# The own states of an S5 scan on GpSimd, one position at a time, in place of local rounds on VectorE and additions on two engines

### What is the reference?

```python
def s5_branch(u, h0_re, h0_im, ...):
    abar_re, abar_im, bbar_re, bbar_im = s5_discretise(a_re, a_im, log_dt, b_re, b_im)
    bu_re = jnp.einsum('blgc,gpc->blgp', ug, bbar_re)
    bu_im = jnp.einsum('blgc,gpc->blgp', ug, bbar_im)
    ...
    acum_re, acum_im, bcum_re, bcum_im = lax.associative_scan(
        complex_affine_combine, (a_seq_re, a_seq_im, bu_re, bu_im), axis=1)
    h_re = acum_re * h0r - acum_im * h0i + bcum_re
    h_im = acum_re * h0i + acum_im * h0r + bcum_im
    y = (jnp.einsum('blgp,gcp->blgc', h_re, c_re) - jnp.einsum('blgp,gcp->blgc', h_im, c_im))
```

### What was edited?

The local rounds, the entry states, both engines' additions and `a_low` are gone. GpSimd makes all 68 own positions one after the other, first the 4 of the decode sequence and then the 64 of the prompt. Each position takes three operations, by a table `coef` of the four signed factors, which four operations fill once. `mask_p` is loaded further ahead on GpSimd's queue, and DVE waits for it at step 39 (together with `sel_p`) instead of in the rest. `s_scan` alone now says that the states are ready. Some small decode buffers (`in_st`) move to where the entry states lay.

```diff
-LOCAL_STEPS = (34, 35, 36, 38, 39, 40)
-LOCAL_EACH = (1, 1, 1, 1, 1, 2)
-MIX_STEP = 43
-MIX_POOL = 4
-SCAN = 8
...
-    h_prod = in_pow("h_prod", [P, 2, 2, STILES])
+    h_prod, coef = (in_pow(n, [P, 2, 2, STILES]) for n in ("h_prod", "coef"))
...
-    in_st = Area(o_pow, o_pow + 1792)
+    in_st = Area(o_ws, o_ws + 2048)
...
-        step(eng, eng.tensor_copy(a_low[:, :, own, :], pw[:, e, :, :, P - 1 - SCAN:P - 1]))
...
             pool.dma_start(sel_p[:, :, :, :], a["sel_p"]).then_inc(s_stage, 16)
+            pool.dma_start(mask_p[:, :], a["mask_p"]).then_inc(s_stage, 16)
...
+            def next_state(x, t):
+
+                step(pool, pool.tensor_tensor(h_prod[:, :, :, :], x.unsqueeze(1).broadcast_to([P, 2, 2, STILES]),
+                                              coef[:, :, :, :], ALU.mult))
+                step(pool, pool.tensor_tensor(h_t[:, :, :], h_prod[:, :, 0, :], h_prod[:, :, 1, :], ALU.add))
+                step(pool, pool.tensor_tensor(hs[:, :, :, t], h_t[:, :, :], hs[:, :, :, t], ALU.add))
...
-            complex_by(hs[:, :, :, OWN_P], h_0[:, :, :], a_bar[:, :, :], hs[:, :, :, OWN_P])
-            for t in range(OWN_P + 1, OWN):
-                complex_by(hs[:, :, :, t], hs[:, :, :, t - 1], a_bar[:, :, :], hs[:, :, :, t])
-
-            pool.wait_ge(s_loc, 1)
-            own = hs[:, :, :, 0:OWN_P].rearrange("p c s (b j) -> p c s b j", j=SCAN)
-            step(pool, pool.tensor_copy(h_in[:, :, :, 0], h_run[:, :, :]))
-            for b in range(1, SCAN):
-                complex_by(h_in[:, :, :, b], h_in[:, :, :, b - 1], a_low[:, :, :, 0], own[:, :, :, b - 1, SCAN - 1])
-            pool.sem_inc(s_hcar, 1)
-
-            pool.wait_ge(s_cq, 1)
-            for j in range(MIX_POOL):
...
+            step.also(pool.tensor_copy(coef[:, 0, 0, :], a_bar[:, 0, :]))
+            step.also(pool.tensor_copy(coef[:, 1, 1, :], a_bar[:, 0, :]))
+            step.also(pool.tensor_copy(coef[:, 1, 0, :], a_bar[:, 1, :]))
+            step(pool, pool.tensor_scalar(coef[:, 0, 1, :], a_bar[:, 1, :], -1.0, None, ALU.mult))
+            for x, t in [(h_0[:, :, :], OWN_P)] + [(hs[:, :, :, t - 1], t) for t in range(OWN_P + 1, OWN)]:
+                next_state(x, t)
+            for x, t in [(h_run[:, :, :], 0)] + [(hs[:, :, :, t - 1], t) for t in range(1, OWN_P)]:
+                next_state(x, t)
             pool.sem_inc(s_scan, 1)
...
-            pool.wait_ge(s_mix, 1)
-            pool.dma_start(mask_p[:, :], a["mask_p"]).then_inc(s_stage, 16)
...
-                if g == 0:
-                    act.wait_ge(s_loc, 1)
...
                 pe.wait_ge(s_scan, 1)
-                pe.wait_ge(s_mix, 1)
...
-            def local_states(j):
...
-            def add_entry_states(j):
...
-                    eng.wait_ge(s_stage, 16)
+                    eng.wait_ge(s_stage, 32)
...
-                    if pr == 0:
-                        eng.wait_ge(s_stage, 32)
```

More of the change, by code:

```diff
@@ L243, in build @@
     w_sum = rest("w_sum", [P, 2, STILES, 2, BLOCKS])
-    h_in = at("h_in", [P, 2, STILES, SCAN], F32, o_ws)
     bf_row = rest("bf_row", [P, HEADS])
@@ L268, in build @@
     decay = in_s("decay", [P, PAGE])
-    a_low = in_s("a_low", [P, 2, STILES, SCAN])
     tot_past = in_s("tot_past", [P, 2])
@@ L316, in build @@
     cum_s = in_w("cum_s", [HEADS, ROWS])
-    h_loc = at("h_loc", [P, 2, 2, STILES, SCAN], F32, o_w)
-    h_mix = at("h_mix", [P, 2, STILES, SCAN], F32, o_hs_end)
-    h_mix_v = at("h_mix_v", [P, 2, STILES, SCAN], F32, o_bs)
     bu_sb = at("bu_sb", [P, 2, 2, 4, OWN], F32, o_v1)
@@ L563, in build @@
     s_ssum, s_ssev = sem("tile_squares_summed"), sem("square_sums_copied")
-    s_loc, s_hcar, s_mix = sem("local_states_ready"), sem("states_in_blocks"), sem("late_positions_ready")
     s_vecs, s_buc = sem("column_vectors_landed"), sem("bu_copied")
@@ L1775, in q_normed @@
                 eng.sem_inc(s_qn, 1)
-            def local_states(j):
[L1780 to L1793, removed]
-            def add_entry_states(j):
-                a_j = [a_low[:, c, :, SCAN - 1 - j].unsqueeze(1).unsqueeze(3).broadcast_to([P, 2, STILES, SCAN])
-                       for c in range(2)]
-                h_j = hs[:, :, :, 0:OWN_P].rearrange("p c s (b j) -> p c s b j", j=SCAN)[:, :, :, :, j]
-                dve(eng, eng.tensor_tensor(h_mix_v[:, :, :, :], h_in[:, :, :, :], a_j[0], ALU.mult))
-                dve(eng, eng.tensor_tensor(h_j, h_j, h_mix_v[:, :, :, :], ALU.add))
-                dve(eng, eng.tensor_tensor(h_mix_v[:, :, :, :], h_in[:, :, :, :], a_j[1], ALU.mult))
-                dve.also(eng.tensor_tensor(h_j[:, 0, :, :], h_j[:, 0, :, :], h_mix_v[:, 1, :, :], ALU.subtract))
-                dve.also(eng.tensor_tensor(h_j[:, 1, :, :], h_j[:, 1, :, :], h_mix_v[:, 0, :, :], ALU.add))
-                dve.settle(eng)
             for m in range(N_WIN * UW):
@@ L1837, in _ @@
                     eng.sem_inc(s_pwe, 1)
[L1838 to L1841, removed]
-                    for j in range(1 + sum(LOCAL_EACH[:r]), 1 + sum(LOCAL_EACH[:r + 1])):
-                        local_states(j)
-                    if r == len(LOCAL_STEPS) - 1:
-                        eng.sem_inc(s_loc, 1)
-                if 0 <= m - MIX_STEP < SCAN - MIX_POOL:
-                    if m == MIX_STEP:
-                        eng.wait_ge(s_hcar, 1)
-                    add_entry_states(MIX_POOL + m - MIX_STEP)
-                    if m - MIX_STEP == SCAN - MIX_POOL - 1:
-                        eng.sem_inc(s_mix, 1)
                 if m == TOT_STEP:
```

### What did one profiled run look like?

How to read it: one execution, slowest core, us unless ns; L and a number is a source line. 1 busy time by engine, 2 the same in 40 slices (tenths; PEclk the granted TensorE clock), 3 DMA queues, 4 the chain that set the end, 5 groups by cost and what they waited for, 6 DMA issues and landing times.

```text
span 1104.5 us, 15949 instructions; the slowest of 8 cores (1095.9 to 1104.5 us)
## 1 busy us (share of the span) xinstructions
PE 1028.7 (93%) x6196; PEld 698.6 (63%) x6196; DVE 839.0 (76%) x1073; ACT 606.4 (55%) x737; POOL 241.6 (22%) x374
## 2 busy tenths in 40 slices
PE   5999999999989897799888998999999999999998
PEld 4799999999877676455554554544444444444444
DVE  5987778645998699565655998888778778877876
ACT  5513344233443334454774776877767666766665
POOL 2584440566200795122220000000000000000000
PEclk9999999999999998899989999999999999999999
DMA  9422140223655456998999999999999999999996
GB/s 273 136 76 77 58 134 20 78 77 119 208 192 174 163 201 158 320 309 286 298 296 329 310 333 329 325 335 325 332 333 327 334 327 327 327 332 331 333 323 232
DMA packets 75451, 270.63 MB, mean 245 GB/s; under 512 B 10140, under 2 KB 10308, under 8 KB 74540
## 3 DMA queue, kind: packets, MB, share of 16 engines
q1 hardware_dynamic: 68976, 251.12, 69.6%
q0 software_dynamic: 5248, 18.22, 5.4%
q10 hardware_dynamic: 1152, 0.28, 0.1%
HBM read 268.40 MB, written 1.18 MB: 244 GB/s over the span
## 4 chain that ended last, share of the span: by engine, by line
PE 44%; DMA 31%; DVE 16%; ACT 5%; issue 3%; SPq 1%; POOL 0%; DVEq 0%; POOLq 0%; ACTq 0%
PE ps L468 19%; DMA w_raw<-w_up 15%; DMA w_raw<-w_down 8%; DVE w_lo L444 8%; PE ps L458 7%; PE ps L454 6%; PE ps L455 5%; ACT w_hi L436 4%; DMA w_raw<-w_gate 3%; DMA x_raw<-x_t 2%; DMA page<-cache_v,idx 1%; PE ps L1195 1%; DMA w_raw<-w_out 1%; PE ps L1364 1%; PE ps L1209 1%
## 5 line engine op out<-in xcount | busy, mean ns | idle before, releaser
L444 DVE TENSOR_TENSOR w_lo<-w_raw,w_hi 128x1024 fp32r<-128x1024 f32 x464 | 572.1, 1244 | 223.8 <-ACT w_hi L436 217.7
L436 ACT ACTIVATE w_hi<-w_raw 128x1024 fp32r<-128x1024 f32 x464 | 489.3, 1059 | 446.8 <-PE ps L468 143.2
L468 PE MATMUL ps<-xn_hi,w_hi 128*128 128x258 f32 x768 | 163.1, 294 | 2.0 <-DVE stage L1752 1.9
L468 PE MATMUL ps<-xn_lo,w_hi 128*128 128x258 f32 x768 | 158.1, 288 | 0.1
L454 PE MATMUL ps<-w_hi,x_hi 128*68 128x512 f32 x352 | 140.3, 399 | 4.1 <-ACT w_hi L436 3.5
L455 PE MATMUL ps<-w_hi,x_lo 128*68 128x512 f32 x352 | 138.5, 394 | 0.0
L468 PEld LDWEIGHTS ps<-xn_hi,w_hi 128*128 128x128 f32 x768 | 123.3, 195 | 6.5 <-DVE stage L1752 2.5
L468 PEld LDWEIGHTS ps<-xn_lo,w_hi 128*128 128x128 f32 x768 | 121.9, 194 | 0.6 <-DVE xn_lo L1666 0.3
L458 PE MATMUL ps<-w_lo,x_hi 128*68 128x512 f32 x352 | 115.8, 410 | 6.2 <-DVE w_lo L444 1.9
L468 PE MATMUL ps<-xn_hi,w_lo 128*128 128x258 f32 x768 | 102.5, 287 | 5.1 <-DVE w_lo L444 5.1
L468 PEld LDWEIGHTS ps<-xn_hi,w_lo 128*128 128x128 f32 x768 | 97.7, 192 | 5.9 <-DVE w_lo L444 5.5
(11 more groups left out here) (405 smaller groups left out, 1315.5 us busy)
## 6 DMA issues: line engine op xcount, KB each, us to landing
w_raw<-w_up SPq DMA_DIRECT2D x176, 512.0 KB, 12.7
w_raw<-w_down SPq DMA_DIRECT2D x88, 512.0 KB, 12.8
w_raw<-w_gate SPq DMA_DIRECT2D x64, 512.0 KB, 6.9
w_raw<-w_kvu SPq DMA_DIRECT2D x48, 512.0 KB, 4.2
w_raw<-w_out SPq DMA_DIRECT2D x32, 512.0 KB, 9.1
w_raw<-w_q SPq DMA_DIRECT2D x16, 512.0 KB, 4.9
w_raw<-w_br_ssm SPq DMA_DIRECT2D x16, 512.0 KB, 10.1
w_raw<-w_br_att SPq DMA_DIRECT2D x16, 512.0 KB, 6.7
```

The costliest lines, as they stand in the source:

```text
L436: act.activation(w_hi[hi_slot[n]][:, :], w_raw[s][:, :], ACT.Copy).then_inc(s_hi, 1)
L444: eng.tensor_tensor(w_lo[s][:, :], w_raw[s][:, :], w_hi[hi_slot[n]][:, :].bitcast(F32), ALU.subtract)\
L468: mm = pe.matmul(ps[:, bank + half, 0:HT], w[:, kt * P:(kt + 1) * P], x[:, s * KW + kt, half * HT:(half + 1) * HT], start=first, stop=last ...
```

### How fast was the old version?

| | us |
|---|---|
| median of 3 runs | 1109.03 |
| lowest, highest | 1107.33, 1114.68 |
| the profiled execution's own time | 1106.32 |
| its span, core 1, the slowest | 1104.5 |
| the cores' spans | 1095.9 to 1104.5 |
| PE busy in the span | 1028.7 (93%) |
| DVE busy | 839.0 (76%) |
| ACT busy | 606.4 (55%) |
| POOL busy | 241.6 (22%) |
| DMA moved | 270.63 MB, mean 245 GB/s |
| mean granted clock, core 1 | 0.983 |

### What was predicted before the run?

Before 435 us DVE holding up PE was taken as the bound, behind it DMA. 17 us off the window less 3 for the page wait gives 14 off the profiled 1106.3: 1092, or 1094 for the median, range 1085 to 1112.

### Faster or slower?

New time over old: 0.9921, so faster.

The changed kernel takes 1100.37 us (median of 7 runs, 1099.63 to 1102.64) against 1109.03 us before: ratio 0.9921, 95% interval 0.9906 to 0.9936, so 8.7 us (0.8%) faster. The forecast was 1094 in a range of 1085 to 1112. The profiled execution took 1100.29 us with a span of 1098.1 us on core 1, where before it was 1106.32 and 1104.5. On every chip some executions show one die at a lower granted clock and a longer time; they are left out, which leaves only two times of e6, and of e8's profile only cores 2, 3, 6 and 7.

The account below looks back on a forecast made before the run.

Parts of the forecast that it names:

- The window: PE's window products end at 418 instead of 435 us: 12.7 us of waits and 4.3 of clock, together 17.
- The q wait stays: PE's 2.8 us wait for the normed q remains, as q's norm has the same work on DVE.
- DVE is not held: GpSimd's small operations beside w_lo cost DVE only 0.05 us each, 3 us in all, on an engine with room.
- The chain: GpSimd's 68 positions from 276.3 us take 1.41 each, plus 0.90 to 0.93 per w_lo; states ready at 424.
- The size of PE's wait: Behind the window, PE stops at 431 for page 0, gathered from 432 and landing at 443.5: about 12 us.
- Its price: The wait for page 0 costs 3 us (0 to 8) at the end, as queued loads keep DMA busy.
- DMA idles while PE waits for page 0: A sign that would prove the prediction wrong; it expected DMA to stay over 0.9 during that wait.
- within 1%: The outcome band of a time within 1% of the kernel before, given a chance of 0.26.
- Rival 1: GpSimd's chain becomes the bound at 2.65 us a position; first gather at 464, time 1121; decided from 452; chance 0.15.
- Rival 2: PE's waits in the window move instead of going, through held w_lo or landings: half the 17 us, 1103; chance 0.20.
- Rival 3: The change costs nothing: chain ready at 418, no page wait, 1091 or a little less; chance 0.10.

Follow-up runs that it names:

- e6: The kernel before without VectorE's four additions of entry states; 1093.25 and 1095.44 us, too few for a ratio.
- e8: The kernel before with six dead GpSimd products of 512 elements ahead of the first gather; 1106.4 us, ratio 1.002.
- e7: The kernel before without VectorE's seven local rounds; 1088.62 us, ratio 0.9858.
- e4: The changed kernel with eight more positions, results thrown away, ahead of the signal that states are ready; 1111.38 us, ratio 1.0013.
- e3: The changed kernel without the prompt positions 32 to 63, so GpSimd is done some 70 us earlier; 1092.26 us, ratio 0.985.
- e2: The changed kernel with the first four gathers right behind the whole chain, ahead of c_t's negation, k_out and the state stores; 1095.27 us, ratio 0.9876.
- e1: The changed kernel with the first four gathers issued inside the chain, behind 60 of its 64 prompt positions; 1094.84 us, ratio 0.9878.
- e10: The kernel of e5 run again on another chip, beside the changed kernel; 1095.63 us, ratio to before 0.9877.
- e12: The kernel of e5 with six further gathers instead of three ahead of the tail; 1094.73 us, ratio to before 0.9869.
- e11: The kernel before with 13 dead GpSimd products of 512 elements ahead of the first gather; 1123.22 us, ratio 1.013.
- e5: The kernel of e1 with the tail (c_t, k_out, state store) behind the next three gathers too; 1085.53 us, ratio to before 0.9832.
- e9: The changed kernel itself run again, on the chip of the three runs after it; 1101.17 us, ratio to before 0.9931.

### Why was the prediction right, and where it was not?

- **The window: right.** It was to end 17 us earlier (12.7 of waits, 4.3 of clock); it ends 17.7 earlier on the mean, and 14.7 on core 1, for which the sum was made: 2.3 us less than forecast, of which the longer q wait is 1.8. The waits for c_row and w_lo are gone and the clock is 1.00. Both deletions contribute (e6 11.0, e7 9.6).
- **The q wait stays: nearly.** 2.8 us grew to 4.6 on core 1, 2.75 to 3.9 on the mean of the cores. DVE's two q operations of 68x1024 take 1.37 us each where they took 1.22, with GpSimd now at work beside them. That is 0.3 us; the rest of the growth isn't settled.
- **DVE is not held: right.** 70.7 of 127 us busy in 291 to 418 (56%; some 60% forecast), and 0.03 us more for each w_lo in 374 to 418, 0.10 in 290 to 350, where 0.05 was forecast. The rule in the Trainium skill, SBUF — State Buffer, "Who interferes with whom", by which whoever has the shared pair first holds it for the whole instruction, is borne out for GpSimd, which is held for the rest of a w_lo (1.26 us for a 0.52 us operation). For DVE the trace shows the other direction to be nearly free with operations of 64 and 128 elements; with 512 it was not the earlier trace rows.
- **The chain: right to 5 us.** A position is 1.44 us free (1.41). The chain runs from 278.2 to 429.2, 151 us or 2.22 each, which is the pace of the old sample steps. It carries 56 w_lo: (151 - 68 x 1.44) / 56 = 0.95 us each (0.90 to 0.93). States at 429 (424 forecast), of which 2 us are the later start; first gather at 436 (432), as the tail took 7 us and not 8.
- **The size of PE's wait: right, with luck in it.** Some 12 us forecast, 12.8 on core 1, 12.5 on the mean. On core 1 the gather went out 4 us later than forecast (436.2 against 432), and PE came to the page 3.6 us later too (434.6 against 431), so the two misses cancel.
- **Its price: wrong.** This is the step that failed: "It costs little at the end ... I charge 3 us (0 to 8)". It costs 9.6 us (17.7 less the 8.1 left at the last scores), three times as much. The premise was that DMA stays busy, with ten buffers and those freed before them until 438 and with 2 MB of pages behind. It did stay busy, and that was the wrong quantity. The prediction named "DMA idles while PE waits for page 0" as what would prove it wrong; DMA didn't idle by its share, and the bytes fell by a third all the same. It also took the queue to be full when PE stops at the level of a 20.7 us landing; PE stopped 14 us behind the window's end, where the table shows 255 GB/s already. With 9.6 in place of 3 the sum is 17 - 9.6 = 7.4 off 1106.3, and 6 is what the profiled executions show, 8.7 the medians. 1100.4 lies in the stated range, but outside the 1087 to 1099 that had a chance of 0.55, and the gain of 0.8% fell into the band "within 1%" that had 0.26: the range was wide enough for a term that was off by 6.6 us.
- **The clock behind the wait: missing.** While PE stands, the granted clock goes to its lower level (0.50), and PE's first products of the next stage run at half speed: 0.63 us a product of 512 columns until 452.7, and 0.40 from 454.3 on. From 447.4 to 453.4 PE does two units and one page in 6.0 us; at the pace behind it (1.4 us a unit, 0.6 a page) that is 3.5. So 2.5 us go there, none of it in the sum. How much of that is a net loss is open: the kernel before has a dip too, to 0.86 and 0.84 on the mean in 28 to 36 us behind its window's end, where the changed kernel reads 0.98 from 32 us on.
- **The rivals.** Rival 1's mechanism is real, though its start at a first gather of 452 was too late: e4, with 449.5, already has all the gain gone. Rival 2 fell by its mechanism; its time (1103) is 3 us from the measured one, the forecast's (1094) 6. Rival 3's time (1091) is what e3 measured (1092.3).

### What carries over to other kernels?

When a stage is bound by loads that recycle buffers, a stall of the engine that frees the buffers costs about its full length once the buffers are full: from the changed kernel to e4 PE's wait grows by 10.1 us and the time by 10 to 11. Estimate the time to that point in bytes, and not by the DMA share: ten buffers of 512 KB over 326 GB/s are some 16 us, and in e4 the DMA stops 18 us behind the window's end. An operation moved onto an in-order queue delays everything behind it there: look at what the next engine needs first from that queue, and put those issues ahead of the work that nothing waits for. Here that is the gathers ahead of the tail (e2), worth 5 us. Setting work back behind them that holds up the next gathers (the last four positions in e1, e10 and e12) gave no more than that. Small GpSimd operations beside VectorE cost GpSimd about a microsecond for each large two-input operation, and VectorE 0.03 to 0.10 us.

### What did the runs show of the hardware?

- The busy share of the DMA engines is not throughput: it read 0.93 to 1.09 with anything from 122 to 365 GB/s. In the changed kernel the bytes were low (157 GB/s) where the weight loads had stopped and page gathers were nearly all that was in flight.
- A gather's landing depends on what else is queued: on the mean 11.6 us from the first gather to the first scores in the changed kernel, and 6.4 and 4.8 us in e4 and e11, where the queues were empty (share 0.00). That fits the price of only 0.7 us for 1 us of delay.
- The same kernel (e5) took 1085.5 us on one chip and 1095.6 on another, while before took 1106.7 and 1109.4. So small differences between kernels are taken by the ratio to before on the same chip, and only e9 to e12 stand beside each other on one chip with the changed kernel among them.
